# Three modulation vectors move from the first output projection into the second part of the delta layer's projections

### What does this kernel compute?

```python
cond = jax.nn.silu(c)                                   # c: (1, 1024)
for layer in range(4):                                  # RG-LRU, gated DeltaNet, pooling, windowed attention
    mod = cond @ ada_w[layer] + ada_b[layer]            # (1, 3072)
    shift, scale, gate = jnp.split(mod[:, None, :], 3, axis=-1)
    h = rms_norm(x, norm_w[layer]) * (1.0 + scale) + shift
    y = mixer[layer](h, ...)                            # input projection, mixing, output projection
    x = x + gate * y                                    # x: (1, 2048, 1024) float32
return rms_norm(x, final_norm_w)

# gated DeltaNet (layer 1): proj = h @ w_in (1024 x 4112), giving q, k, v, gate z and two scalars per head;
# causal convolution of width 4 and SiLU on q, k, v; triangular systems of each 64-step chunk; a recurrence over chunks
```

### What does the change do?

The 48 pieces are no longer loaded, accumulated and reduced in layer 0's residual phase, but in units 8 to 15 of the second part of the delta layer's projections (first half of the sequence). VectorE accumulates six pieces at the end of each unit. SyncE loads up to six pieces at the beginning of its turn for a unit, one piece behind: pieces 0 to 4 in unit 8, 5 to 10 in unit 9, and the last, 47, after the loop. The pieces go into five buffers instead of six, and buffers and sums lie in arrays that the phase no longer needs by then. TensorE reduces one block after units 10, 11, 12, 14 and 15 have issued their first level product, and the sixth ahead of the last rows of v.

```diff
@@ Modulation.__init__: buffers and sums can be given
-        self.acc = [core.sb(f"{tag}_ada_sums{i}", [P, cols], F32, ctx) for i in range(accs)]
+        self.acc = sums or [core.sb(f"{tag}_ada_sums{i}", [P, cols], F32, ctx)[:, :] for i in range(accs)]
@@ residual phase
-        elif half == 0 and layer == 0 and depth > 2:
-            late = Modulation(core, ctx, A, [(1, GATE), (2, SHIFT), (2, SCALE)], tag, core.bank[3], CH, 6, 2)
...
-                if late and j == 3:
-                    core.fence(sp)
-                    late.load(sp, 0, 6)
-                if late and j > 3:
-                    late.load(sp, 4 * j - 10, 4 * j - 6)
...
-                if late and j >= 6 and j % 2 == 0:
-                    late.reduce(pe, (j - 6) // 2)
...
-            if late:
-                late.reduce(pe, 5)
...
-                if late and 3 <= j <= 14:
-                    late.accumulate(dve, 4 * (j - 3), 4 * (j - 2))
...
-            if late:
-                late.finish(dve)
@@ delta layer's projection phase
+        late = None
+        if half == 0 and A["ada_w"].shape[0] > 2:
+            flat_x, flat_ab = (t[:, :, :].rearrange("p a b -> p (a b)") for t in (X, Ab))
+            places = [k_sq[:, :], sq[:, :], eq[:, :], flat_x[:, 0:CH], flat_x[:, CH:2 * CH]]
+            late = Modulation(core, ctx, A, [(1, GATE), (2, SHIFT), (2, SCALE)], tag, bank[3], CH, 5, 2, places,
+                              [flat_ab[:, 0:CH], flat_ab[:, CH:2 * CH]])
...
@@ SyncE, second part, at the beginning of unit u
+                if late and u == LATE_FROM:
+                    sp.wait_ge(s_xst, 64)
+                    sp.wait_ge(s_ks, UNITS)
+                    sp.wait_ge(s_sum, UNITS)
+                    sp.wait_ge(s_qe, UNITS)
+                if late and u >= LATE_FROM:
+                    late.load(sp, max(0, 6 * (u - LATE_FROM) - 1), 6 * (u - LATE_FROM) + 5)
                 if u:
                     keep(VR, u - 1, vrow[(u - 1) % 2], s_vr, u, st_kd)
...
+            if late:
+                late.load(sp, 6 * (UNITS - LATE_FROM) - 1, late.pieces)
             core.clear_last(sp)
@@ TensorE, second part
                 level_first(u)
+                for t in range(len(late.blocks) if late else 0):
+                    if u == LATE_FROM + (KT * t + KT - 1) // 6 + 1:
+                        late.reduce(pe, t)
+            if late:
+                late.reduce(pe, len(late.blocks) - 1)
             v_rows(UNITS - 1)
@@ VectorE, second part, at the end of unit u
+                if late and u == LATE_FROM:
+                    dve.wait_ge(s_xst, 64)
+                if late and u >= LATE_FROM:
+                    late.accumulate(dve, 6 * (u - LATE_FROM), 6 * (u - LATE_FROM) + 6)
             level(UNITS - 1)
             level(UNITS)
+            if late:
+                late.finish(dve)
...
+LATE_FROM = 8
```

More of the change, by code:

```diff
@@ L264, with __init__ @@
 class Modulation:
-    def __init__(self, core, ctx, A, jobs, tag, bank, cols, bufs, accs=1, places=None):
+    def __init__(self, core, ctx, A, jobs, tag, bank, cols, bufs, accs=1, places=None, sums=None):
         self.nc, self.core, self.jobs, self.bank = core.nc, core, jobs, bank
@@ L298, in accumulate @@
                     dve.wait_ge(self.summed, t - len(self.acc) + 1)
-                ins = V.tensor_scalar(acc[:, :], piece, cond[:, 0:1], None, op0=ALU.mult)
+                ins = V.tensor_scalar(acc, piece, cond[:, 0:1], None, op0=ALU.mult)
             else:
                 dve.wait_ge(self.used, m)
-                ins = V.scalar_tensor_tensor(acc[:, :], piece, cond[:, k:k + 1], acc[:, :],
+                ins = V.scalar_tensor_tensor(acc, piece, cond[:, k:k + 1], acc,
                                              op0=ALU.mult, op1=ALU.add)
@@ L584, in residual_phase @@
         s_hi = core.sem(f"{tag}_h_rounded")
-        ada, late = None, None
+        ada = None
         if half == 0 and ingest:
```

### Where does the old version spend its time?

The page is one execution under the profiler, slowest core; times in us unless marked ns, Lnnn a source line. Parts: engine busy times, 40 slices in busy tenths (PEclk is TensorE's granted clock), DMA queues, the critical chain, the costliest instruction groups (busy, mean ns, idle before and its releaser), DMA issues.

```text
span 3517.2 us, 50463 instructions
## 1 busy us (share of the span) xinstructions
PE 3361.2 (96%) x19519; PEld 2725.7 (77%) x19519; DVE 2368.0 (67%) x3804; ACT 1508.4 (43%) x2637; POOL 964.9 (27%) x495
## 2 busy tenths in 40 slices
PE   6998899899999999999989999999998999999998
PEld 3776688777887777888867777887778877788877
DVE  5888889763467776556566767996535664666555
ACT  4665365333344124322466665653333431342234
POOL 1004233211243125222510043431112422432243
PEclk8999999999999999999989999999999999999999
DMA  4434455444752533111231122554448321221112
GB/s 173 134 113 142 117 147 150 123 110 134 255 183 78 167 102 89 51 37 31 73 131 56 47 73 78 165 137 117 127 117 335 100 61 45 70 73 37 37 49 102
DMA packets 569020, 383.91 MB, mean 109 GB/s; under 512 B 67802, under 2 KB 522445, under 8 KB 568781
## 3 DMA queue, kind: packets, MB, share of 16 engines
q1 hardware_dynamic: 568781, 380.68, 35.9%
HBM read 299.01 MB, written 80.54 MB: 108 GB/s over the span
## 4 chain that ended last, share of the span: by engine, by line
PE 73%; DVE 14%; DMA 3%; issue 3%; ACT 3%; SPq 1%; POOL 1%; PEldq 0%; ACTq 0%; DVEq 0%; PEld 0%; POOLq 0%
PE bank L236 54%; DVE dnp_conv L1920 3%; PE bank L255 2%; DVE dnp_diag_term L1998 2%; PE bank L2452 1%; DVE dnp_diag_inv L2001 1%; PE bank L2661 1%; DVE h_lo L759 1%; PE bank L2702 1%; PE bank L2688 1%; PE bank L2220 1%; PE bank L1605 1%; POOL w_lo L218 1%; DVE res_ada_sums L302 1%; DVE res_h L747 1%
## 5 line engine op out<-in xcount | busy, mean ns | idle before, releaser
L236 PE MATMUL bank<-h_hi,w_hi 128*128 128x512 f32 x3488 | 1417.4, 406 | 34.3 <-DVE pool_silu L2543 8.7
L236 PE MATMUL bank<-h_hi,w_lo 128*128 128x512 f32 x3488 | 1369.4, 393 | 0.0
L236 PE MATMUL bank<-h_lo,w_hi 128*128 128x512 f32 x3488 | 1368.4, 392 | 0.0
L218 POOL TENSOR_TENSOR w_lo<-w_raw,w_hi 128x1024 fp32r<-128x1024 f32 x262 | 654.0, 2497 | 1370.4 <-ACT w_hi L209 1369.8
L236 PEld LDWEIGHTS bank<-h_hi,w_hi 128*128 128x128 f32 x3488 | 660.7, 189 | 200.3 <-issue 34.6
L236 PEld LDWEIGHTS bank<-h_lo,w_hi 128*128 128x128 f32 x3488 | 661.7, 190 | 141.5 <-issue 12.4
L236 PEld LDWEIGHTS bank<-h_hi,w_lo 128*128 128x128 f32 x3488 | 660.2, 189 | 143.2
L209 ACT ACTIVATE w_hi<-w_raw 128x1024 fp32r<-128x1024 f32 x292 | 307.4, 1053 | 355.0 <-PE bank L236 229.8
L1920 DVE SCALAR_TENSOR_TENSOR dnp_conv<-dnp_raw,dn_conv_w,dnp_conv 128x512 f32<-128x512 f32 x288 | 270.7, 940 | 221.9 <-ACT dnp_conv L1742 214.7
L127 POOL TENSOR_TENSOR h_lo<-y,h_hi 128x512 fp32r<-128x512 f32 x72 | 111.4, 1559 | 506.6 <-ACT h_hi L118 506.1
L786 DVE TENSOR_TENSOR res_sq_total<-res_sq_total,res_sq 128x512 f32<-128x512 f32 x140 | 151.2, 1080 | 52.3 <-ACT res_sq L911 51.1
(11 more groups left out here) (336 smaller groups left out, 4824.8 us busy)
## 6 DMA issues: line engine op xcount, KB each, us to landing
dnr_in<-dn_planes SPq DMA_DIRECT2D x112, 512.0 KB, 7.0
dn_planes<-y SPq DMA_DIRECT2D x192, 256.0 KB, 2.5
w_raw<-in_dn_w_in SPq DMA_DIRECT2D x64, 512.0 KB, 4.4
w_raw<-in_swa_w_in SPq DMA_DIRECT2D x36, 512.0 KB, 3.6
w_raw<-in_rg_w_in SPq DMA_DIRECT2D x32, 512.0 KB, 4.4
w_raw<-in_rg_w_out SPq DMA_DIRECT2D x32, 512.0 KB, 3.6
w_raw<-in_dn_w_out SPq DMA_DIRECT2D x32, 512.0 KB, 3.4
w_raw<-in_pool_w_in SPq DMA_DIRECT2D x32, 512.0 KB, 4.2
```

Source lines behind the costliest of these rows:

```text
L218: alu.tensor_tensor(self.lo[j % SLOTS][:, :, :], self.raw[j % 2][:, :, :], self.hi[j % SLOTS][:, :, :].bitcast(F32), ALU.subtract).then_in ...
L236: ins = self.nc.tensor.matmul(out, w[slot][:, k, :], x[:, k, cols], start=(k == 0 and n == 0), stop=(k == KT - 1 and n == 2))
```

### How fast was the old version?

| what | before |
|---|---|
| median of three runs | 3517.0 us |
| profiled execution, its own time | 3518.98 us |
| its span | 3517.2 us |
| TensorE (PE) busy | 3361.2 us, 96% |
| VectorE (DVE) busy | 2368.0 us, 67% |
| ScalarE (ACT) busy | 1508.4 us, 43% |
| GpSimd (POOL) busy | 964.9 us, 27% |
| chain that ended last | PE 73%, DVE 14%, DMA 3%, issue 3%, ACT 3% |
| mean granted TensorE clock | 0.981 of full speed |

### Did it help?

New time over old: 1.0055, so slower.

| what | before | after |
|---|---|---|
| median | 3516.6 us (4 runs) | 3535.5 us (4 runs, 3534.75 to 3538.74) |
| profiled execution, its own time | 3518.98 us | 3535.34 us |
| its span | 3517.2 us | 3533.6 us |
| VectorE (DVE) busy | 2368.0 us | 2372.6 us |
| TensorE (PE) busy | 3361.2 us | 3372.0 us |

The kernel became slower by 18.9 us: ratio 1.0055, 95% interval 1.0043 to 1.0068. The forecast was 3527 us with a range of 3505 to 3545.

The account below looks back on a forecast made before the run. VectorE was taken to set the pace where the work leaves; where it goes, TensorE was full and VectorE had room but was held by late pieces. Sum: 3517 - 31 + 35 + 6 = 3527 us, range 3505 to 3545.

Parts of the forecast that it names:

- the output projection would give back 31 us: First output projection, first half: without forming the three vectors it becomes like the second half's, 138.1 to 107.2 us, 31 saved.
- VectorE would be held at the end of each unit by the late piece: Delta layer units: the sixth piece, requested in SyncE's next turn, holds VectorE until 896.9; its convolution otherwise starts at 889.49.
- 4.4 us of waiting for TensorE: At a unit boundary: the held convolution delays level copies that end 3.0 us before TensorE's product, so TensorE waits 4.4 us.
- The forecast's reason why the hold repeats: Across unit boundaries: late level copies also delay the gate store that opens SyncE's round, so TensorE's 4.4 us wait repeats.
- 35 us for seven boundaries: Delta layer, units 8 to 15: about 5 us lost at each of seven unit boundaries, 35 us added.
- 6 us at the end: After the last unit: the last piece (3.1 + 0.75 us), its store turn and the reduction delay the final levels, about 6 us.
- The strongest way to the other side, 3498 us: Delta layer: VectorE's idle time hides late pieces; only 6 us at the end and 6 of reductions paid; faster had chance 0.18.

### Why was the prediction right?

The main cause: with five buffers for the six pieces that VectorE adds in a unit, the change requests the sixth at the start of SyncE's next turn, behind that unit's stores and the eight loads for the next level of the small inverses. In VectorE's program the next convolution, and the level copies that TensorE's next small product needs, stand behind that addition. VectorE waited 57.8 us for pieces in units 8 to 15 and delivered the copies late. With that one request moved into the unit's own turn, and nothing else changed, the kernel took 3510.9 us: 3.1 us faster than the kernel before, measured beside it at 3514.0, where the change as made was 18.9 us slower. So the place of that request cost 22 us, more than the whole loss.

**That the output projection would give back 31 us, as the same projection in the second half, which forms no vectors, was 31 us shorter: right.** It went from 138.1 to 106.3 us, and unit 8 started 33.1 us earlier. With the vectors left out altogether the kernel took 3481.3 us, 32.7 less than before. A twin stage that lacks the work in question is a direct measurement; it held the clock's share too (0.89 before, 0.98 after).

**That VectorE would be held at the end of each unit by the late piece: right, and shown.** The forecast counted a hold until 7.4 us after the usual start of the convolution, and 4.4 us of waiting for TensorE. (It read the slack of the level copies as 3.0 us; with the last copy, which its rows did not show, it was 2.6.) In the trace VectorE stood still 6.0 to 11.1 us at each of the seven boundaries, for pieces that landed at a median of 4.7 us after their request, where the forecast used 3.1. TensorE waited for the copies at four boundaries only, 7.1, 6.3, 8.9 and 5.0 us, 27.3 us in all. From unit 9 on a long unit was followed by a short one with no wait of note. The forecast's reason why the hold repeats, that late copies delay the stores of SyncE's round, has a more direct form in the trace: the last request of each turn waited until VectorE had added the late piece, whose buffer it needs, 15.2 us over seven turns, and the stores stood behind it.

**35 us for seven boundaries: 41.9 measured, and the nearness is in part luck.** Against a run with only the first five pieces ever loaded, whose units took 105.5 us, the change's 141.2 us are 35.8 longer. About 25 of these are waits of TensorE; the forecast had seven of 5 us where there were four longer ones. The other 10.7 are matmuls at a slower clock, which it left out. Accumulations and reductions add 4.8 us (105.5 against 100.7 without the vectors), and 1.4 us is the distance of the run without the vectors to the 99.3 of before. The forecast let the reductions fall into the waits.

Nor had it a term for the pieces' traffic. In the kernel as changed this shows little: the stores landed at a median of 4.1 us, against 4.2 with five pieces only, and TensorE waited 0.3 us for level loads. But it bounds what a repair gives back. With the request moved the units still took 116.7 us, and with a sixth buffer and all six pieces requested at the start of the turn 116.6, 11 us more than the 105.5. With six buffers, where the pieces stand directly ahead, the stores landed at a median of 6.6 us. The Trainium skill, in "DMA: Bandwidth & Descriptors", section "Queues, rings and completion order", says that each DMA engine consumes a ring's descriptors in order; the later landing behind the pieces agrees. How much of the 11 us is this and how much the 3.0 us that six requests take of each of SyncE's turns stays open.

**TensorE's clock was left out.** In units 8 to 15 its granted clock was 0.85 after the change, 0.98 with only five pieces loaded, and it was busy 113.6 against 102.9 us with practically the same instructions. So 10.7 of the 35.8 us between these two are matmuls at the slow level (1.2 GHz), and about 25 the waits (27.6 against 2.4). After the wait of 8.88 us that ended at 863.89, and the small products and the reduction behind it, the matmuls start 0.43 us apart, and later 0.23; the mean granted clock is 0.50 from 867.0 to 870.3 and 1.00 from 870.6 on:

```profile
867.79 0.63 PE L236 MATMUL bank<-h_lo,w_hi 128*128 128x512 f32 x1
868.22 0.63 PE L236 MATMUL bank<-h_hi,w_lo 128*128 128x512 f32 x1
868.64 0.63 PE L236 MATMUL bank<-h_hi,w_hi 128*128 128x512 f32 x1
...
871.12 0.39 PE L236 MATMUL bank<-h_lo,w_hi 128*128 128x512 f32 x1
871.35 0.39 PE L236 MATMUL bank<-h_hi,w_lo 128*128 128x512 f32 x1
```

The Trainium skill, in "TensorE: Matmul & The Clock Gate", Part 1, says that the array is gated to the lower of two clocks after idleness; this trace agrees.

**6 us at the end: 7.6 by the trace, but not for the reason given** (16.5 us at the second round of the recurrence, less the 8.9 at unit 15). The forecast put the time down to the last piece, its landing and SyncE's turn. That piece held nothing: requested at 920.84, it landed 3.1 us later, and VectorE, which had five others to add first, came to it at 924.04 without a wait. TensorE's last reduction waited 4.4 us for these accumulations, and just as long in the run with only five pieces loaded, where no piece can be late. It then itself took 1.86 us, and TensorE's granted clock from the last convolution to the recurrence was 0.66 against 1.00 before. So the size was near by luck.

**The strongest way to the other side, 3498 us, did not come, but its mechanism was real.** When VectorE never has to wait for a piece, which the run with only five pieces loaded brings about, the kernel takes 3498.4 us. With all data moving and six buffers it took 3508.3 us, 8.5 us faster than the kernel before beside it, where the run with five pieces was 15.6 us faster. Most of what separates the two is the 11 us in the units described above.

The sum of 3527 us was 8.5 us low. In the profiled executions the units cost 7 us more than forecast and the end 1.6, while the gain was 2 us larger, which makes 6.5; the rest is that the medians differ by 18.9 us and the profiled executions by 16.4.

### What carries over to other kernels?

Before moving background loads into a stage with idle time, follow one buffer through the issuing queue: which request stands behind which wait, and which engine stops in program order until it lands. Here one buffer too few cost 22 us, by the run with the request moved, to 27 us, by the run with a sixth buffer, of the 33 us that the move had gained, although the busy shares said that there was room. Then count the moved bytes against the stores and loads that the stage itself waits for, which need not keep their old durations, and the requests against the time that the issuing engine has left in its turn.

### What was not expected of the hardware?

The stores in these units, among them those that the next loads wait for, slowed from a median landing time of 4.2 to 6.6 us when six 256 KB loads stood directly ahead, although the DMA engines were busy only 0.66 of that stretch (0.46 with five pieces loaded in all). And four waits of 5 to 9 us between dense stretches went with a mean granted TensorE clock of 0.85, against 0.98 in the run without them, so that in this stretch each microsecond waited cost some 0.4 us more in slow matmuls (10.7 on 25).
